# Own-block gate projection in three single passes instead of one full float32 pass, with VectorE's rows around attention reordered and the exponential's table loaded before the wait

## The edit

The weights ("rg", 0) and ("rg", 1) leave the set `WHOLE`, so their four halves (10 to 13) get a hi and a lo copy and are multiplied by `project_split`. The ring of hi buffers is laid out anew and its first ten places are given by hand. ScalarE runs an Exp of a dummy tile before it waits for the maxima of a softmax. ScalarE's block 5 modulation is cut in two and the hi copies are put around it. VectorE takes the four lo copies around `block_lo(5, ...)`; `keys(4)`, `scale_block(6)`, `gate_row(2)`, `mod2_row(3)`, `gate_row(3)`, `keys(5)` and `gate_row(5)` change places.

```diff
-WHOLE = set(WEIGHTS[3:9]) | {("up", 0)}
+WHOLE = set(WEIGHTS[3:5] + WEIGHTS[7:9]) | {("up", 0)}
...
-HI_SLOT, HI_BEFORE = ring_slots(len(SPLIT), [(0, len(SPLIT))] * 2 + [(2, 6)] * 2 + [(6, len(SPLIT))] * (HI_LO + 2))
+OWN_HALVES = 10
+EARLY_HI = 5
+HI_SLOT, HI_BEFORE = ring_slots(len(SPLIT), [(0, len(SPLIT))] * 2 + [(0, OWN_HALVES)] * 2 + [(0, len(SPLIT))] +
+                                [(OWN_HALVES, len(SPLIT))] * (HI_LO + 1), (0, 1, 2, 3, 0, 1, 4, 0, 3, 4))
...
-        HIS = [MIXA, PRT, PR, PR + 4 * KB] + [WKV + 32 * KB + 4 * KB * i for i in range(HI_LO)] + [HT + 12 * KB, OWN]
+        HIS = [MIXA, PRT, PR, PR + 4 * KB, OWN] + [WKV + 32 * KB + 4 * KB * i for i in range(HI_LO)] + [HT + 12 * KB]
...
-            project_own(10, BANK_RG, lambda n: attend(0) if n == 2 else None)
+            project_split(10, BANK_RG, lambda n: attend(0) if n == 2 else None)
...
             def exps(r):
+                act.activation(sd2[:, :], eps[:, :], ACT.Exp)
                 act.wait_ge(s_nm, r + 1)
...
             exps(0)
-            modulate(5)
+            weight_hi(10)
+            weight_hi(11)
+            act.wait_ge(s_qkt, 1)
+            weight_hi(12)
+            modulate(5, [0])
             copy_probs(0)
+            weight_hi(13)
+            modulate(5, [1])
...
             normalise(0)
+            weight_lo(10)
+            weight_lo(11)
+            weight_lo(12)
             block_lo(5, 0)
+            keys(4)
+            weight_lo(13)
             block_lo(5, 1)
             gate_row(2)
+            scale_block(6)
             mod2_row(3)
-
-            keys(4)
-            scale_block(6)
-            gate_row(3)
 
             biased(1)
             add_squares(7)
             normalise(1)
             block_lo(6, 0)
+            gate_row(3)
             block_lo(6, 1)
+            keys(5)
             mod2_row(4)
-            keys(5)
             gate_row(4)
             scale_block(7)
             mod2_row(5)
             block_lo(7, 0)
+            gate_row(5)
             block_lo(7, 1)
-            gate_row(5)
```

More of the change, by code:

```diff
@@ L78, in split_no, with ring_slots @@
     return SPLIT.index(n)
-def ring_slots(users, spans):
+def ring_slots(users, spans, given=()):
     slots, before, held = [], [], [None] * len(spans)
@@ L85, in ring_slots @@
         free = [i for i, (first, last) in enumerate(spans) if first <= n < last]
-        slot = min(free, key=lambda i: -1 if held[i] is None else held[i])
+        slot = given[n] if n < len(given) else min(free, key=lambda i: -1 if held[i] is None else held[i])
         slots.append(slot)
@@ L565, in project_own, with project_split @@
                     mm.then_inc(s_used, 1)
-            def project_split(first, bank):
+            def project_split(first, bank, before=None):
                 for n in range(first, first + 4):
+                    if before is not None:
+                        before(n - first)
                     wait_half(n)
@@ L957, in weight_hi @@
                     act.wait_ge(s_used, SPLIT[before] + 1)
-                elif slot >= 4 + HI_LO:
+                elif slot >= EARLY_HI + HI_LO:
                     act.wait_ge(s_block, BLOCKS)
-                elif slot >= 4:
-                    act.wait_ge(s_free, (slot - 4) // 2 + 1)
+                elif slot >= EARLY_HI:
+                    act.wait_ge(s_free, (slot - EARLY_HI) // 2 + 1)
+                elif slot == EARLY_HI - 1:
+                    act.wait_ge(s_used, 10)
                 act.activation(hi_half(n), raw_half(n), ACT.Copy).then_inc(s_whi, 1)
@@ L1161, in _ @@
             gc.then_inc(s_gatec, 1)
-            half = [10]
+            half = [OWN_HALVES + 4]
             def next_hi(count):
```

## The program it belongs to

```python
h = rms_norm(x, norm1_g) * (1.0 + scale1) + shift1
proj = h @ w_in                       # columns: aq ak av rq rk rv rg
attn = sliding_window_sink_attention(aq, ak, av, q_norm_g, k_norm_g, sinks)
ret  = silu(rg) * groupnorm(retention(rq, rk, rv)) * norm_gain
x = x + gate1 * (concat([attn, ret]) @ w_out)
h = rms_norm(x, norm2_g) * (1.0 + scale2) + shift2
x = x + gate2 * (square(relu(h @ w_mlp1)) @ w_mlp2)
```

## Baseline

| | |
|---|---|
| time of 3 runs, median (lowest to highest) | 290.37 us (289.91 to 291.01) |
| profiled execution: its time, span of its slowest core (core 2) | 292.15 us, 290.6 us |
| spans of the eight cores | 284.9 to 290.6 us |
| PE busy / DVE busy / ACT busy | 266.5 / 209.6 / 165.8 us |
| PE busy from 104 to 168 us | 63.4 of 64 us |
| DVE lo<-raw,hi 128x1024 (L1250), mean of 72 | 1221 ns |
| ACT hi<-raw 128x1024 (L962), mean of 72 | 1053 ns |
| load of one 1024 KB piece of `w_in`, issue to landing, median of 7 | 12.1 us |
| the two issues of the `rg` weights | 101.3 and about 105.4 us |
| mean DMA share, 120 to 136, 136 to 152, 176 to 266 us | 0.81, 0.58, 1.00 |

### One profiled run, no edit

One profiled execution on the slowest core, in us unless ns is written; L12 is line 12 of the kernel. 1 busy time (PEld: TensorE's weight loads), 2 busy tenths in 40 slices (PEclk: granted clock), 3 DMA queues, 4 the chain that ended last, 5 costly groups with the idle time before them and its releaser, 6 DMA issues.

```text
span 290.6 us, 4280 instructions; the slowest of 8 cores (284.9 to 290.6 us)
## 1 busy us (share of the span) xinstructions
PE 266.5 (92%) x1324; PEld 203.1 (70%) x1324; DVE 209.6 (72%) x270; ACT 165.8 (57%) x258; POOL 4.2 (1%) x9
## 2 busy tenths in 40 slices
PE   0089999799999999999999999979999999999994
PEld 0057676578988658558878864747788888888783
DVE  0544364238969796796697946885999999899783
ACT  3505343357693525945935015778987698678650
POOL 1020000020000000000000000000000000000000
PEclk9999999979999999999999999999999999999999
DMA  5999998899559999689368899999999999999901
GB/s 109 308 292 310 309 285 259 225 303 306 226 167 272 318 317 349 232 255 320 160 177 360 196 277 355 324 347 339 336 345 309 315 333 335 335 346 330 375 23 72
DMA packets 29485, 81.01 MB, mean 279 GB/s; under 512 B 1872, under 2 KB 11288, under 8 KB 28440
## 3 DMA queue, kind: packets, MB, share of 16 engines
q1 hardware_dynamic: 28832, 79.24, 84.2%
q0 software_dynamic: 240, 0.68, 1.0%
q10 hardware_dynamic: 392, 0.82, 0.9%
HBM read 80.22 MB, written 0.52 MB: 278 GB/s over the span
## 4 chain that ended last, share of the span: by engine, by line
PE 71%; SPq 14%; DMA 5%; DVE 4%; issue 3%; ACT 1%; DVEq 0%; ACTq 0%
PE ps L473 17%; PE ps L475 17%; PE ps L477 16%; SPq L407 7%; SPq L438 6%; DMA raw<-in_w_ada 5%; PE ps L564 4%; PE ps L766 2%; PE ps L551 2%; PE ps L896 1%; PE ps L876 1%; PE ps L694 1%; PE ps L686 1%; PE ps L507 1%; PE ps L650 1%
## 5 line engine op out<-in xcount | busy, mean ns | idle before, releaser
L1250 DVE TENSOR_TENSOR lo<-raw,hi 128x1024 fp32r<-128x1024 f32 x72 | 83.8, 1221 | 4.7 <-ACT hi L962 4.6
L962 ACT ACTIVATE hi<-raw 128x1024 fp32r<-128x1024 f32 x72 | 71.3, 1053 | 5.1 <-DMA raw<-in_w_mlp 4.6
L473 PE MATMUL ps<-wkv_hi,ht_hi 128*128 128x512 f32 x112 | 37.3, 414 | 0.0
L475 PE MATMUL ps<-wkv_lo,ht_hi 128*128 128x512 f32 x112 | 34.8, 392 | 0.0
L477 PE MATMUL ps<-wkv_hi,ht_lo 128*128 128x512 f32 x112 | 34.6, 390 | 0.0
L477 PEld LDWEIGHTS ps<-wkv_hi,ht_lo 128*128 128x128 f32 x112 | 21.0, 188 | 4.7
L475 PEld LDWEIGHTS ps<-wkv_lo,ht_hi 128*128 128x128 f32 x112 | 21.0, 188 | 4.7
L473 PEld LDWEIGHTS ps<-wkv_hi,ht_hi 128*128 128x128 f32 x112 | 19.9, 191 | 5.3 <-issue 2.4
L473 PE MATMUL ps<-hi,hidt_hi 128*128 128x512 f32 x64 | 20.8, 396 | 0.1
L475 PE MATMUL ps<-lo,hidt_hi 128*128 128x512 f32 x64 | 20.4, 390 | 0.0
L477 PE MATMUL ps<-hi,hidt_lo 128*128 128x512 f32 x64 | 20.4, 390 | 0.0
(11 more groups left out here) (201 smaller groups left out, 415.4 us busy)
## 6 DMA issues: line engine op xcount, KB each, us to landing
raw<-in_w_mlp SPq DMA_DIRECT2D x32, 1024.0 KB, 21.3
raw<-in_w_ada SPq DMA_DIRECT2D x32, 512.0 KB, 9.9
raw<-in_w_ada SPq DMA_DIRECT2D x8, 1024.0 KB, 10.4
raw<-in_w_in SPq DMA_DIRECT2D x7, 1024.0 KB, 12.1
wkv_f<-in_w_in SPq DMA_DIRECT2D x8, 512.0 KB, 13.7
stg<-x_later SPq DMA_DIRECT2D x5, 512.0 KB, 8.8
raw<-in_w_out SPq DMA_DIRECT2D x4, 512.0 KB, 8.3
raw<-in_w_out SPq DMA_DIRECT2D x2, 1024.0 KB, 12.6
```

Source lines behind the costliest of these rows:

```text
L473: pe.matmul(b, thi, w, start=first, stop=False)
L475: pe.matmul(b, thi, w, start=False, stop=False)
L962: act.activation(hi_half(n), raw_half(n), ACT.Copy).then_inc(s_whi, 1)
L1250: dve.tensor_tensor(lo_half(n), raw_half(n), hi_half(n).bitcast(F32), ALU.subtract).then_inc(s_wlo, 1)
```

## Expected

TensorE was taken to bound the kernel where the change acts; of its 2.1 us gain, 0.3 to 1.0 us remain after waiting for the second softmax, so 290.4 - 0.7 = 289.7 us, range 288.1 to 291.2.

## Measured

Run time went up by 1.4%.

| | before | after |
|---|---|---|
| time, median of 6 runs | 290.69 us | 294.96 us |
| lowest to highest of 5 of them | 289.91 to 292.00 us | 293.39 to 295.27 us |
| ratio after/before, 95% interval | | 1.0136 [1.0109, 1.0162] |
| profiled execution: time, span of its slowest core | 292.15 us, 290.6 us (core 2) | 293.39 us, 291.6 us (core 6) |
| median span of the cores of die 0 / die 1 | 286.4 / 286.4 us | 290.1 / 290.0 us |

The changed kernel is 1.36% slower, 0.0136*290.7 = 4.0 us. The ratio leaves out one disturbed run of each kernel.

A forecast was written before the change was run, and what follows sets the result against it.

The forecast's parts named there:

- TensorE saves 1.4 to 1.6 us in the gate projection: In the `rg` projection, eight float32 products taking 7.06 us become 24 split products taking 5.6 us.
- The table load ahead of the wait takes 1.28 us off the first softmax: The first softmax ends 1.28 us earlier, as its table load no longer follows the wait.
- TensorE gets its wait of 0.57 us back: Before turning the first softmax's probabilities TensorE stood 0.57 us; regaining it, TensorE begins block 5 about 2.1 us earlier.
- VectorE's four extra copies delay the second softmax: Four lo copies (4.9 us) and a later block 5 modulation start the second softmax at 131.9 to 132.6, not 130.98 us.
- This term of 0.3 to 1.0 us: At the second probabilities, what remains of TensorE's 2.1 us gain after it waits 1.2 to 1.9 us.
- Later blocks, output projection and MLP follow TensorE; rows delayed there have room: After the second softmax, later stages follow TensorE and delayed rows have room; the whole kernel gains 0.7 us.
- The strongest way to the other side: Second softmax ends 1.5 to 2 us later, time near 291.9 us; slower by over 0.5% had chance 0.11.
- a late half of the gate weights: Gate weights' second half lands late (12.1 us after 105.4 us or more); second softmax ends 1.5 to 2 us later.
- block 7's tokens holding ScalarE before its exponentials: Block 7's tokens, loaded only once block 5 is modulated, hold ScalarE; second softmax ends 1.5 to 2 us later.

## Afterwards

### Why the prediction was wrong

The main cause of the measured outcome: the change sums a row of the adaLN weights (gate row 3) behind the second softmax instead of ahead of it, and that sum is what frees a buffer for the next load (mod2 row 6, 1 MB). The load moves out of a stretch in which the DMA engines have idle time into one from which they are full until the last MLP weights have landed, and the output and MLP weights behind it land late. On core 3, mod2 row 6 is issued at 137.53 us instead of 125.35 us. With that one load held back in the otherwise unchanged old kernel, to about the place in the work where the change puts it, the kernel became 1.13% slower [0.86%, 1.39%], 3.3 us, against the 1.36%, 4.0 us, of the whole change. And with four of the sixteen later row units left out of both kernels (4 MB of loads, and 9.4 us of sums on VectorE), the changed one is about 1.2 us faster than the old one.

A second, smaller delay comes from ScalarE and not from the rows: it modulates block 5 later, behind the new hi copies, and block 7's tokens and mod2 row 4 are issued only then (26.7 and 30.4 us after the start of `rq` on the mean of the cores, 21.6 and 25.4 us before).

Point by point:

- *TensorE saves 1.4 to 1.6 us in the gate projection, 24 short products for 8 float32 ones.* Right in kind, a little less in size: on core 6 the products took 5.8 us where the old ones took 7.06 us on core 2, 1.3 us less, and 0.29 us of it goes to a new wait for the copy of the probabilities (7.1 us from the first product to block 5, with the attention step between them, against 8.1 us).
- *The table load ahead of the wait takes 1.28 us off the first softmax, and TensorE gets its wait of 0.57 us back.* Right for the core that it was read on: the load lies in idle time and the wait before the first `turn_probs` is gone. But only four of the eight cores had that wait before (0.37 to 0.97 us); the others had nothing to get back.
- *VectorE's four extra copies delay the second softmax, TensorE waits 1.2 to 1.9 us for it and keeps 0.3 to 1.0 us.* The wait is about right: 1.73 us on core 6 and 1.09 to 1.11 us on the seven others. What was to be left of the gain wasn't: on the mean of the cores TensorE turns the second probabilities 43.1 us after the start of `rq`, as before. This term of 0.3 to 1.0 us measured nothing, mostly as the savings ahead of it were smaller. In the two kernels with fewer loads the changed one does so 0.7 us earlier.
- *Later blocks, output projection and MLP follow TensorE; rows delayed there have room.* This is the step that failed. I asked of each delayed row only whether its sum was still in time for its reader, and it was. I did not ask what waits for its buffer. The share of the DMA engines stood ahead of the prediction: 0.81 from 120 to 136 us, 0.58 from 136 to 152 us, 1.00 from 176 to 266 us, so a megabyte not fetched in the first stretch had to be fetched where there was no room for it. Between the second probabilities and the last addition TensorE did not stay level but lost 3.4 us on the mean of the cores: 2.0 us before the output projection, where every core now waits 0.8 to 3.0 us for its weights, and 1.4 us behind it. By 100 us after the start of `rq`, 1.1 MB of each core's stream was missing, an estimated 3.3 us at the 337 GB/s that it then ran at.
- *The strongest way to the other side is a late half of the gate weights, or block 7's tokens holding ScalarE before its exponentials.* The first happened on one core of eight, core 6, the slowest of the profiled execution: ScalarE waited 1.23 us for the second half of the gate weights. From there to the end of block 5's modulation it worked without a pause, VectorE waited for that modulation (1.04 us), and the second softmax, and with it part of TensorE's 1.73 us, came late by about as much. The second did not happen: block 7's tokens were issued 4.3 us later on core 3, but before its exponentials ScalarE stood waiting for VectorE (3.57 us on core 6) and not for them. Neither is the way by which the kernel became slower. With the tokens and mod2 row 4 held back in the old kernel it lost 0.67% [0.42%, 0.92%], 2.0 us, by way of the load queue, not of the softmax.

The old kernel with the new order of rows and the early table, but without the split, is 0.99% slower [0.60%, 1.38%], and mod2 row 6 is again the one load that is much later in it. So most of the loss belongs to the order of the rows and not to the three passes. But the order can't simply be put back: with the split in and the old order, block 5 waited 4.22 us for `keys(4)`, VectorE's copy of block 4's keys, on core 3, and the kernel was 1.33% slower [1.04%, 1.62%].

Open: how the 4.0 us divide between the late row 6 and the earlier stall (tokens and row 4). Held back in the old kernel they cost 3.3 and 2.0 us, more in sum than the change does, and the second of these runs made row 6 2.7 us later as well. Open too is why two of the eight cores lost nothing with row 6 held back, and why the cores move fewer bytes between 50 and 100 us. Whether gate row 3 could be summed at a third place at which neither the softmax nor its buffer loses wasn't tried.

### What to carry to other kernels

An instruction that reads a ring buffer also schedules the next load. Before moving it later, look up who gets its buffer, and in the page whether the DMA engines have idle time where the load would now fall. Where the DMA share is 1.0 from some point to the end, what the kernel has fetched by then counts, as well as whether each tile is in time: compare the megabytes moved up to that point. Here they showed where the time was lost, but did not give its size. And look at all cores: a wait of 0.57 us on the slowest one was no wait at all on four of the eight.

### What the runs showed of the hardware that was not expected

A wait of some microseconds cost TensorE more than its length, by its clock. On core 3 of the changed kernel TensorE did nothing for 3.03 us before the output projection:

```profile
166.29 3.03 PE L771 MATMUL ps<-raw,mixa 128*128 128x512 f32 x4 [3.03 <-DMA raw<-in_w_out]
...
170.65 1.88 PE L771 MATMUL ps<-raw,mixa 128*128 128x512 f32 x4
```

The same core's stretches, columns as above:

```profile
166.00:169.00 3.00, 2.71 (x4) 1.15 (x5) 0.00 (x0) 0.00 (x0) 0.00 (x0) 0.67 1.05 180
169.00:172.00 3.00, 3.00 (x13) 2.16 (x12) 0.00 (x0) 0.60 (x1) 0.00 (x0) 0.76 1.00 274
```

The granted clock fell from 1.00 to 0.67 and 0.76 in these stretches, part of the time at the lower of its two levels, 1.2 instead of 2.4 GHz, and the same four records took 3.03 us where they took 1.88 us later. After 4.04 us of nothing on core 1 of the kernel with the one late load they took 3.75 us, at 0.50. After 2.00 us on core 6 of the changed kernel the clock stayed at 1.00. The length of the wait alone doesn't decide it: in the changed kernel 2.44 us on core 5 left the clock at 1.00 and the four records at 1.95 us, while 2.51 us on core 7 brought it to 0.65 and 0.78:

```profile
166.31 3.45 PE L771 MATMUL ps<-raw,mixa 128*128 128x512 f32 x4 [2.51 <-DMA raw<-in_w_out]
```

From the output projection's start to the MLP's it is 25.5 us on core 3 of the changed kernel and 23.7 us on the same core of the kernel before. So a late load was paid for twice on some cores. By the Trainium skill, TensorE: Matmul & The Clock Gate (What's actually happening), a block of the hardware sets the clock by how busy the array has been; these rows agree in that the clock fell only behind a stretch in which TensorE had been idle.

A full DMA share did not mean full bandwidth. From 65 to 75 us after the start of `rq`, the share was 1.02 in the kernel before and 1.04 in the changed one, and the cores moved 241 and 217 GB/s, against 337 GB/s in the MLP. Gate and mod2 rows and the output weights are under way there; which of them is slow, and why, was not taken apart.
